# Splitting w2 and the activations into high and rest parts in the full expert blocks behind tails

## The chip, the cores and the metric

One Trainium2 chip; the kernel runs on one core. The metric is device time in microseconds (us) of one execution; less is better. The engines are TensorE (PE: matmuls; PEld: its weight loads), VectorE (DVE), ScalarE (ACT), GpSimd (POOL) and SyncE (SP, which here only issues DMA transfers).

## What is computed

One layer of an encoder: a projection, an RWKV-7 scan and a differential attention, an output projection with routing, a mixture of experts, and a gated embedding. The change touches the mixture of experts alone. Each of 1024 tokens goes to 4 of 32 experts, and an expert computes for its tokens:

```python
hcat = x_blk @ w1[e] + b1[e]                      # 1024 -> 2048
glu = jnp.minimum(hcat[:, :D_FF], SWIGLU_LIMIT)
lin = jnp.clip(hcat[:, D_FF:], -SWIGLU_LIMIT, SWIGLU_LIMIT)
act = glu * jax.nn.sigmoid(SWIGLU_ALPHA * glu) * (lin + 1.0)
return (act @ w2[e] + b2[e]).astype(jnp.float32)  # 1024 -> 1024
```

All inputs and the output are float32.

## The kernel before

The layer runs in stages, one behind the other: projection, scan, attention, mixing and routing, then `expert_rows` (the experts) and `finish`. In `expert_rows` an expert's tokens are cut into one full block of 128 rows and, if it has more than 128 tokens, one or more tails of 32 rows. Experts with tails come first, in a loop in which the tails run ahead of the full block (`blocks`, `tail`, `full`); then the experts without tails (`full_alone`).

The weights of an expert lie in six SBUF slots of 128x(8x512) float32: `w[0]` to `w[3]` hold w1's columns (`W1_SLOTS` = 4), `w[4]` and `w[5]` the two halves of w2's columns. SP loads a slot for the next expert, with its bias rows, as soon as the semaphore `used[c]` says that the full block has read it; it goes through the slots in order.

A product of w1 in a full block is made of three products in fp32r, a float32 form that TensorE streams faster. The operands are split for it: ScalarE casts a slot to its high part (`high`, L1561, two halves of 128x2048, into `w_high[c]`), and VectorE subtracts to get the rest (`rest`, L1644), written over the slot itself, whose place `w_rest[c]` shares. The rows x are split likewise (`copy_x`, L1555 and L1630 to L1637). TensorE then sums high x high, rest x high, high x rest into a PSUM bank `hc[c]`. Behind tails (`product` with `halves`, L1819 to L1824) it starts a slot when half of its high part is there, and takes the high part's 16 matmuls first, then the 8 of the rest.

The product of w2 (`part` inside `full`, L1863) takes w2 and the activations `aT` in float32 as they are; a float32 matmul runs as two instructions.

The order in a full block is written out by hand for each engine:

- TensorE (`full`): products of slots 0 to 2; transposes of the first half of the activations into `tp[0]`; product of slot 3; transposes of the next rows (`turn_x`, into `tp[1]` and `tp[0]`); the w2 products of the first half of the activations, all of slot 4 and 3 of 4 of slot 5; a wait for `act1` and for `copy_x`; transposes of the second half into `tp[1]`; the rest of slot 5's first half; a wait for `act_copied`; the second half of slots 4 and 5.
- VectorE (`full`): rests of slots 0 to 2; `half(0)` (glu0, lin0, mul0, act0); rest of slot 3; `half(1)`; `copy_x` for the next rows; `low_columns` (the output's copy out of `hc[4]`).
- ScalarE (`full`): high parts of slots 0 to 3 with sigmoid 0 ahead of the last; copy of the first half of `aT` (`copy_act`, L1570); sigmoid 1; `copy_x`; copy of the second half; `store` (the output's other half and its two DMA transfers).
- POOL: the gather of the next rows (`fetch`), released by `turn_x`.

A tail (`tail`) reads w1 and w2 in float32 from the slots (L1839, L1856); ahead of its w2 product it waits for slots 4 and 5 to be loaded. It runs ahead of its expert's full block, so the slots are still whole there.

Of the kernel before, what the change touches and what calls it, by code (L numbers as in the profile page):

```python
# [8 lines left out]
F32R = mybir.dt.float32r  # L9
# [6 lines left out]
P = 128  # L16
T, D = 1024, 1024
NT = T // P
ND = D // P
HALF = 512  # L20
# [1345 lines left out]
def expert_rows(nc, k, m, row_of, row_token, chosen, placed, counted, there, token, scattered, x_at, w1, w2, w_gate, biases, yb, w, w_high, w_rest):  # L1366
# [22 lines left out]
    with ExitStack() as ctx:  # L1389
# [22 lines left out]
        x_tail = sb("xtail", [P, ND, TAIL])  # L1412
        glu = [sb(f"glu{h}", [P, HALF]) for h in range(2)]
        lin = [sb(f"lin{h}", [P, HALF]) for h in range(2)]
        sig = sb("sig", [P, HALF])
        act_t = sb("actt", [P, D_FF])
        aT = sb("aTt", [P, ND, P])
        yo = sb("yo", [P, D])
        yo_tail = sb("yo_tail", [P, 2 * P])
# [13 lines left out]
        table_set = sem("sigmoid_set")  # L1433
        plan_made, counts_made = sem("p_made"), sem("p_counts")
        dves, x_rest, high_made, rest_made = sem("e_dves"), sem("x_rest"), sem("high_made"), sem("rest_made")
        tail_made, table_made, table_step = sem("x_tail_made"), sem("table_made"), sem("table_step")
# [115 lines left out]
        def _(act):  # L1552
# [28 lines left out]
            def tail(n, i, t, b):  # L1581
# [4 lines left out]
                act.sem_inc(y_high, 1)  # L1586

            def full(n, i):
                for c in range(W1_SLOTS):
                    act.wait_ge(used[c], n)  # L1590
                    high(c, i)
                    if c == 2:
                        sigmoid(0, n, P)
                copy_act(0, n)
                sigmoid(1, n, P)
                copy_x(n + 1)
                copy_act(1, n)
                store(n, i)
# [27 lines left out]
        def _(dve):  # L1626
# [13 lines left out]
            def rest(c, i):  # L1640

                for h in range(2):
                    dve.wait_ge(high_made, i * PARTS_OF_W + c * 2 + h + 1)
                    nc.vector.tensor_tensor(part_of(w_rest[c], h), part_of(w[c], h), part_of(w_high[c], h), ALU.subtract  # L1644
                                            ).then_inc(rest_made, 1)

            def multiplied(line, h, n, rows):
                line(f"mul{h}", nc.vector.scalar_tensor_tensor(out=lin[h][0:rows, :], in0=lin[h][0:rows, :], scalar=1.0,
                                                               in1=glu[h][0:rows, :], op0=ALU.add, op1=ALU.mult))
                dve.wait_ge(sigmoid_done, n * 2 + 1 + h)  # L1650
                line(f"act{h}", nc.vector.tensor_tensor(act_t[0:rows, h * HALF:(h + 1) * HALF], lin[h][0:rows, :],
                                                        sig[0:rows, :], ALU.mult))
# [32 lines left out]
            def full(n, i):  # L1685
                line = Line(dve, dves, V, n)
                for c in range(W1_SLOTS - 1):
                    rest(c, i)
                half(0, line, n)
                rest(W1_SLOTS - 1, i)  # L1690
                half(1, line, n)
                copy_x(n + 1)
                low_columns(n)
# [93 lines left out]
        def _(pe):  # L1787
# [40 lines left out]
            def tail(n, i, t, b):  # L1828
# [29 lines left out]
                for c in (4, 5):  # L1858
                    ends[c].then_inc(used[c], 1)

            def full(n, i, halves=True):
                def part(c, q):
# [8 lines left out]
                product(W1_SLOTS - 1, i, halves)  # L1871
                pe.wait_ge(act_copied, n * 2 + 1)
                turn_x(n + 1)
                for c in (4, 5):
                    pe.wait_ge(w_loaded[c], i * 32 + 32)
                    bias_row(hc[c][:], c)
# [864 lines left out]
def build_layer(nc, x, p, norm_mix_g, w_in, rw_mu, rw_w0, rw_w2, rw_a0, rw_a2, rw_g2, rw_k_k, rw_k_a, rw_r_k,  # L2741
# [20 lines left out]
    with ExitStack() as ctx:  # L2762
# [39 lines left out]
        with ExitStack() as late:  # L2802
            sb = lambda name, shape, dt=F32: late.enter_context(nc.sbuf_tensor(name, shape, dt))
            w, w_rest = [], []
            for c in range(SLOTS):
                at = (nc.sbuf_base + 31) // 32 * 32
                w.append(sb(f"wslot{c}", [P, ND, HALF]))
                if c < W1_SLOTS:

                    w_rest.append(nc.alloc_sbuf_tensor_at(f"wrest{c}", [P, ND, HALF], F32R, offset=at))  # L2810
            w_high = [sb(f"whigh{c}", [P, ND, HALF], F32R) for c in range(W1_SLOTS)]
# [24 lines left out]
```

## Time and profile before

| What | Value |
|---|---|
| Median of three runs | 3330.2 us (3326.13 to 3335.16) |
| The profiled execution | 3329.16 us, span 3327.6 us |
| Ahead of the experts (0 to 1561 us) | TensorE busy 1316 us, VectorE 877 us |
| Experts with tails (1561 to 2482 us) | TensorE busy 859 us, VectorE 489 us, ScalarE 319 us |
| Experts without tails (2482 to 3178 us) | TensorE busy 696 us, VectorE 446 us, ScalarE 311 us |
| `finish` (3178 us to the end) | TensorE busy 103 us, VectorE 78 us |

All rows but the first are of one profiled execution. Its span runs from the first to the last instruction; what the execution takes beyond that lies around the program. The busy time of an engine is the time in which at least one of its instructions runs; a matmul's end is modelled, and matmuls overlap, so that the distance between the starts of two says more than the length of one.

### The profile page before, as it was taken

What the parts mean: (1) busy time and instruction counts of PE and PEld (TensorE: products, weight loads), DVE (VectorE), ACT (ScalarE), POOL (GpSimd) and SP (SyncE); (2) the same over time, 40 slices, a digit from 0 to 9 for tenths busy, and PEclk for the clock granted to TensorE, in tenths of its full rate; (3) what the DMA queues carried; (4) which work ended last, traced back from release to release, by engine and by line L of the source; (5) the groups of instructions that cost most, each with busy time, mean ns of one, the idle gap of its engine ahead of it and who ended that gap; (6) DMA issues with size and microseconds to landing.
All of it is one profiled execution on the core that took longest, in us unless ns stands there. A gap on an engine that the chain in (4) does not pass through costs nothing. (4 is left out here: it accounts for less than half of the span.)

```text
span 3327.6 us, 64228 instructions
## 1 busy us (share of the span) xinstructions
PE 2974.3 (89%) x23674; PEld 2085.8 (63%) x23675; DVE 1890.6 (57%) x2603; ACT 1288.7 (39%) x1789; POOL 446.7 (13%) x598
## 2 busy tenths in 40 slices
PE   6999969999996888693999999999989999999968
PEld 4877758888885665581555544545556666666646
DVE  4578634444443577673645544646566666666665
ACT  3343323333332676351323332323344444444421
POOL 2324212221221000022001001100000000000030
PEclk8999989999997899795999999999999999999989
DMA  5233423232333200546676765776769999999964
GB/s 167 63 129 116 174 90 118 90 96 89 106 104 116 90 26 13 163 102 177 244 248 218 260 234 180 255 254 211 256 243 322 337 335 335 335 336 335 336 254 145
DMA packets 370088, 641.18 MB, mean 193 GB/s; under 512 B 42092, under 2 KB 121656, under 8 KB 368952
## 3 DMA queue, kind: packets, MB, share of 16 engines
q1 hardware_dynamic: 323048, 523.40, 44.9%
q10 hardware_dynamic: 21536, 65.02, 5.6%
q0 software_dynamic: 25424, 51.70, 4.9%
q8 instruction: 49, 0.80, 0.1%
q14 instruction: 31, 0.25, 0.0%
HBM read 530.66 MB, written 109.33 MB: 192 GB/s over the span
## 5 line engine op out<-in xcount | busy, mean ns | idle before, releaser
L1644 DVE TENSOR_TENSOR wrest<-wslot,whigh 128x2048 fp32r<-128x2048 f32 x264 | 586.7, 2283 | 10.8 <-ACT whigh L1561 10.0
L1561 ACT CAST whigh<-wslot 128x2048 fp32r<-128x2048 f32 x264 | 483.7, 1900 | 1.4 <-issue 1.4
L1863 PE MATMUL hc<-wslot,aTt 128*128 128x512 f32 x1024 | 455.9, 598 | 0.0
L1863 PEld LDWEIGHTS hc<-wslot,aTt 128*128 128x128 f32 x1024 | 186.8, 190 | 233.1 <-issue 212.6
L1811 PE MATMUL hc<-whigh,xparts 128*128 128x512 f32 x544 | 223.7, 411 | 0.0
L1812 PE MATMUL hc<-wrest,xparts 128*128 128x512 f32 x544 | 216.5, 398 | 0.0
L1813 PE MATMUL hc<-whigh,xparts 128*128 128x512 f32 x544 | 216.2, 397 | 0.0
L258 ACT COPY N<-pb 128x256 f32<-128x256 f32 x288 | 107.3, 373 | 267.7 <-PE pb L384 248.4
L1565 ACT ACTIVATE sig<-glu 128x512 f32<-128x512 f32 (+1 forms) x80 | 50.6, 632 | 401.1 <-DVE glu L1656 341.1
L1819 PE MATMUL hc<-whigh,xparts 128*128 128x512 f32 x480 | 196.4, 409 | 0.0
L1820 PE MATMUL hc<-whigh,xparts 128*128 128x512 f32 x480 | 190.2, 396 | 0.0
L2684 PE MATMUL zp<-u_high,winh 128*128 128x512 f32 x432 | 173.6, 402 | 10.2 <-DVE winr L2496 10.2
L1658 DVE TENSOR_SCALAR lin<-hc 128x512 f32<-128x512 f32 x64 | 44.2, 691 | 224.2 <-PE hc L1813 175.9
L328 DVE TENSOR_TENSOR X<-pb,X 128x256 f32<-128x256 f32 x160 | 67.9, 424 | 182.5 <-PE pb L384 178.8
L2684 PE MATMUL zp<-u_high,winr 128*128 128x512 f32 x432 | 169.2, 392 | 0.0
L2684 PE MATMUL zp<-u_rest,winh 128*128 128x512 f32 x432 | 169.2, 392 | 0.0
L1570 ACT COPY aTt<-etp 128x512 f32<-128x512 f32 x64 | 37.5, 587 | 329.1 <-PE etp L1790 329.1
L1509 POOL DMA_DIRECT2D gidx<-row_token x49 | 27.8, 568 | 847.7 <-issue 847.7
L1824 PE MATMUL hc<-wrest,xparts 128*128 128x512 f32 x480 | 125.9, 399 | 1.7
L1811 PEld LDWEIGHTS hc<-whigh,xparts 128*128 128x128 f32 x544 | 103.0, 189 | 37.7 <-issue 15.6
L1813 PEld LDWEIGHTS hc<-whigh,xparts 128*128 128x128 f32 x544 | 103.0, 189 | 25.0
L384 PE MATMUL pb<-X,N 64*64 64x64 f32 x2560 | 106.5, 222 | 13.0 <-DVE X L328 11.2
(414 smaller groups left out, 5736.5 us busy)
## 6 DMA issues: line engine op xcount, KB each, us to landing
wslot<-in_w SPq DMA_DIRECT2D x192, 2048.0 KB
expert_out<-zeros ACTq DMA_DIRECT2D x15, 2048.0 KB, 7.8
scan_ops<-res SPq DMA_DIRECT2D x8, 2048.0 KB, 9.6
opt<-scan_ops SPq DMA_DIRECT2D x64, 256.0 KB, 3.0
expert_out<-yo ACTq DMA_DIRECT2D x64, 256.0 KB, 7.2
win<-in_w_in SPq DMA_DIRECT2D x27, 512.0 KB, 4.2
wslot<-in_w_ple_gate SPq DMA_DIRECT2D x4, 2048.0 KB
expert_out<-zeros ACTq DMA_DIRECT2D x1, 7168.0 KB, 21.2
```

Source lines behind the costliest of these rows:

```text
L258: line(name, nc.scalar.copy(out[:], blocks(ps)))
L384: mm = lambda out, lhsT, rhs, start=True, stop=True: nc.tensor.matmul(out, lhsT, rhs, start=start, stop=stop)
L1561: nc.scalar.copy(part_of(w_high[c], h), part_of(w[c], h)).then_inc(high_made, 1)
L1644: nc.vector.tensor_tensor(part_of(w_rest[c], h), part_of(w[c], h), part_of(w_high[c], h), ALU.subtract).then_inc(rest_made, 1)
L1811: nc.tensor.matmul(hc[c][:], x[:, HIGH, q, :], w_high[c][:, q, :], start=False, stop=False)
L1812: nc.tensor.matmul(hc[c][:], x[:, HIGH, q, :], w_rest[c][:, q, :], start=False, stop=False)
L1813: last = nc.tensor.matmul(hc[c][:], x[:, REST, q, :], w_high[c][:, q, :], start=False, stop=(q == ND - 1))
L1819: nc.tensor.matmul(hc[c][:], x[:, HIGH, q, :], w_high[c][:, q, :], start=False, stop=False)
L1820: nc.tensor.matmul(hc[c][:], x[:, REST, q, :], w_high[c][:, q, :], start=False, stop=False)
L1824: last = nc.tensor.matmul(hc[c][:], x[:, HIGH, q, :], w_rest[c][:, q, :], start=False, stop=(q == ND - 1))
L1863: return nc.tensor.matmul(hc[c][:], aT[:, q, :], w[c][:, q, :], start=False, stop=(q == ND - 1))
L2684: last = nc.tensor.matmul(zp[q % 2][:, half], a[s][:, kt, :], b[:, kt, half], start=(kt == 0 and n == 0), stop=(kt == ND - 1 and n == 2))
```

## The change

In full blocks behind tails the w2 product, too, is made of three fp32r products. Full blocks of experts without tails, and all tails, are as before.

- ScalarE: `high2` casts slots 4 and 5 into `w_high[0]` and `w_high[1]`, which w1's products of this block have released. `high_act` casts the transposed activations into `aT_high`, which lies where `aT` lies, in place of `copy_act`. The new order is high2(4), first half of the activations, high2(5), sigmoid 1, `copy_x`, second half, store.
- VectorE: `rest2` writes w2's rests over slots 4 and 5 (`w_rest` now has six places). `rest_act` writes the rests of the activations into `aT_rest[h]`, which lies where `glu[h]` lies. The new order behind the rest of slot 3 is rest2(4) first half, rest_act(0), rest2(4) second half, `half(1)`, rest2(5) first half, rest_act(1), rest2(5) second half, `copy_x`, `low_columns`.
- TensorE: `second` takes the place of the float32 products: by_high and by_rest for slot 4 and by_high for slot 5 with the first half of the activations, then the second transposes, now into `hc[0]`, then the rest of slot 5's first half, a wait for rest_act(1), and the second halves, slot 4 ahead of slot 5. There is a new wait ahead of `turn_x`, for rest_act(0); the wait for `copy_x` ahead of the second transposes is gone.

```diff
--- before.py
+++ after.py
@@ -1410,11 +1410,17 @@
         xg = sb("xg", [P, D])
         x = nc.alloc_sbuf_tensor_at("xparts", [P, 2, ND, P], F32R, offset=x_at)
         x_tail = sb("xtail", [P, ND, TAIL])
-        glu = [sb(f"glu{h}", [P, HALF]) for h in range(2)]
+        glu, aT_rest = [], []
+        for h in range(2):
+            at = (nc.sbuf_base + 31) // 32 * 32
+            glu.append(sb(f"glu{h}", [P, HALF]))
+            aT_rest.append(nc.alloc_sbuf_tensor_at(f"aTrest{h}", [P, Q, P], F32R, offset=at))
         lin = [sb(f"lin{h}", [P, HALF]) for h in range(2)]
         sig = sb("sig", [P, HALF])
         act_t = sb("actt", [P, D_FF])
+        aT_at = (nc.sbuf_base + 31) // 32 * 32
         aT = sb("aTt", [P, ND, P])
+        aT_high = nc.alloc_sbuf_tensor_at("aThigh", [P, ND, P], F32R, offset=aT_at)
         yo = sb("yo", [P, D])
         yo_tail = sb("yo_tail", [P, 2 * P])
         set_by = sb("set_by", [P, 1])
@@ -1432,6 +1438,7 @@
         passed_pe, tail_stored = sem("pe_passed"), sem("tail_out")
         table_set = sem("sigmoid_set")
         plan_made, counts_made = sem("p_made"), sem("p_counts")
+        high2_made, rest2_made, act_rest = sem("high2_made"), sem("rest2_made"), sem("act_rest")
         dves, x_rest, high_made, rest_made = sem("e_dves"), sem("x_rest"), sem("high_made"), sem("rest_made")
         tail_made, table_made, table_step = sem("x_tail_made"), sem("table_made"), sem("table_step")
         V = Steps("glu0 lin0 mul0 act0 glu1 lin1 mul1 act1")
@@ -1585,16 +1592,28 @@
                 copy_x(n + 1)
                 act.sem_inc(y_high, 1)
 
+            def high2(c, n, i):
+                act.wait_ge(w_loaded[c], i * 32 + 32)
+                act.wait_ge(used[c - W1_SLOTS], n + 1)
+                for h in range(2):
+                    nc.scalar.copy(part_of(w_high[c - W1_SLOTS], h), part_of(w[c], h)).then_inc(high2_made, 1)
+
+            def high_act(h, n):
+                act.wait_ge(act_turned, n * 2 + 1 + h)
+                nc.scalar.copy(aT_high[:, Q * h:Q * h + Q, :], quad((tp[0], hc[0])[h][:])).then_inc(act_copied, 1)
+
             def full(n, i):
                 for c in range(W1_SLOTS):
                     act.wait_ge(used[c], n)
                     high(c, i)
                     if c == 2:
                         sigmoid(0, n, P)
-                copy_act(0, n)
+                high2(4, n, i)
+                high_act(0, n)
+                high2(5, n, i)
                 sigmoid(1, n, P)
                 copy_x(n + 1)
-                copy_act(1, n)
+                high_act(1, n)
                 store(n, i)
 
             def full_alone(n, i):
@@ -1643,6 +1662,16 @@
                     dve.wait_ge(high_made, i * PARTS_OF_W + c * 2 + h + 1)
                     nc.vector.tensor_tensor(part_of(w_rest[c], h), part_of(w[c], h), part_of(w_high[c], h), ALU.subtract
                                             ).then_inc(rest_made, 1)
+
+            def rest2(c, h, i):
+                dve.wait_ge(high2_made, i * 4 + (c - W1_SLOTS) * 2 + h + 1)
+                nc.vector.tensor_tensor(part_of(w_rest[c], h), part_of(w[c], h), part_of(w_high[c - W1_SLOTS], h),
+                                        ALU.subtract).then_inc(rest2_made, 1)
+
+            def rest_act(h, n, i):
+                dve.wait_ge(act_copied, n * 2 + 1 + h)
+                nc.vector.tensor_tensor(aT_rest[h][:], quad((tp[0], hc[0])[h][:]),
+                                        aT_high[:, Q * h:Q * h + Q, :], ALU.subtract).then_inc(act_rest, 1)
 
             def multiplied(line, h, n, rows):
                 line(f"mul{h}", nc.vector.scalar_tensor_tensor(out=lin[h][0:rows, :], in0=lin[h][0:rows, :], scalar=1.0,
@@ -1688,7 +1717,13 @@
                     rest(c, i)
                 half(0, line, n)
                 rest(W1_SLOTS - 1, i)
+                rest2(4, 0, i)
+                rest_act(0, n, i)
+                rest2(4, 1, i)
                 half(1, line, n)
+                rest2(5, 0, i)
+                rest_act(1, n, i)
+                rest2(5, 1, i)
                 copy_x(n + 1)
                 low_columns(n)
 
@@ -1858,6 +1893,38 @@
                 for c in (4, 5):
                     ends[c].then_inc(used[c], 1)
 
+            def second(n, i):
+
+                first, last = range(Q), range(Q, ND)
+
+                def by_high(c, part):
+                    pe.wait_ge(high2_made, i * 4 + (c - W1_SLOTS) * 2 + part[0] // Q + 1)
+                    for q in part:
+                        nc.tensor.matmul(hc[c][:], aT_high[:, q, :], w_high[c - W1_SLOTS][:, q, :], start=False, stop=False)
+                        nc.tensor.matmul(hc[c][:], aT_rest[q // Q][:, q % Q, :], w_high[c - W1_SLOTS][:, q, :], start=False, stop=False)
+
+                def by_rest(c, part):
+                    pe.wait_ge(rest2_made, i * 4 + (c - W1_SLOTS) * 2 + part[0] // Q + 1)
+                    for q in part:
+                        end = nc.tensor.matmul(hc[c][:], aT_high[:, q, :], w_rest[c][:, q, :], start=False,
+                                               stop=(q == ND - 1))
+                    return end
+
+                for c in (4, 5):
+                    pe.wait_ge(w_loaded[c], i * 32 + 32)
+                    bias_row(hc[c][:], c)
+                by_high(4, first)
+                by_rest(4, first)
+                by_high(5, first)
+                pe.wait_ge(dves, V("act1", n))
+                turn(hc[0], act_t, 1).then_inc(act_turned, 1)
+                by_rest(5, first)
+                pe.wait_ge(act_rest, i * 2 + 2)
+                by_high(4, last)
+                by_rest(4, last).then_inc(used[4], 1)
+                by_high(5, last)
+                by_rest(5, last).then_inc(used[5], 1)
+
             def full(n, i, halves=True):
                 def part(c, q):
                     return nc.tensor.matmul(hc[c][:], aT[:, q, :], w[c][:, q, :], start=False, stop=(q == ND - 1))
@@ -1870,7 +1937,12 @@
                 turn(tp[0], act_t, 0).then_inc(act_turned, 1)
                 product(W1_SLOTS - 1, i, halves)
                 pe.wait_ge(act_copied, n * 2 + 1)
+                if halves:
+                    pe.wait_ge(act_rest, i * 2 + 1)
                 turn_x(n + 1)
+                if halves:
+                    second(n, i)
+                    return
                 for c in (4, 5):
                     pe.wait_ge(w_loaded[c], i * 32 + 32)
                     bias_row(hc[c][:], c)
@@ -2805,9 +2877,7 @@
             for c in range(SLOTS):
                 at = (nc.sbuf_base + 31) // 32 * 32
                 w.append(sb(f"wslot{c}", [P, ND, HALF]))
-                if c < W1_SLOTS:
-
-                    w_rest.append(nc.alloc_sbuf_tensor_at(f"wrest{c}", [P, ND, HALF], F32R, offset=at))
+                w_rest.append(nc.alloc_sbuf_tensor_at(f"wrest{c}", [P, ND, HALF], F32R, offset=at))
             w_high = [sb(f"whigh{c}", [P, ND, HALF], F32R) for c in range(W1_SLOTS)]
             expert_rows(nc, k, m, row_of, row_token, chosen, placed, counted, there, token, scattered, x_at, w1[0], w2[0], w_ple_gate[0], biases, yb, w, w_high, w_rest)
             finish(nc, k, h1, yb, row_of, gates, e, e_inv, w, w_high, w_rest, x_at, out)
```

## Rows read from the trace of the kernel before

**Rows 1.** Busy microseconds of engines by stretch; then clock, DMA share, GB/s.

```profile
1561.00:2482.00 921.00, 859.18 (x4619) 487.58 (x4619) 489.14 (x509) 318.88 (x278) 85.94 (x96) 0.95 0.67 236
2482.00:3178.00 696.00, 696.00 (x2550) 443.23 (x2549) 446.48 (x377) 311.35 (x242) 37.40 (x32) 1.00 0.90 327
```

**Rows 2.** Costliest groups: busy us, mean ns of one, idle before them.

```profile
L1644 DVE TENSOR_TENSOR wrest<-wslot,whigh 128x2048 fp32r<-128x2048 f32 x264 | 586.7, 2283 | 10.8 <-ACT whigh L1561 10.0
...
L1863 PE MATMUL hc<-wslot,aTt 128*128 128x512 f32 x1024 | 455.9, 598 | 0.0
...
L1863 PEld LDWEIGHTS hc<-wslot,aTt 128*128 128x128 f32 x1024 | 186.8, 190 | 233.1 <-issue 212.6
...
L1824 PE MATMUL hc<-wrest,xparts 128*128 128x512 f32 x480 | 125.9, 399 | 1.7
```

**Rows 3.** Timeline of one block, TensorE: start, us, line, count, [wait].

```profile
2022.04 1.03 PE L1790 MATMUL etp<-ident,xg 128*128 128x128 f32 x8
...
2023.01 0.60 PE L1800 MATMUL hc<-bslot,bones 3*128 3x512 bf16 x2
...
2023.54 6.28 PE L1863 MATMUL hc<-wslot,aTt 128*128 128x512 f32 x14
...
2029.65 0.60 PE L1790 MATMUL etp<-ident,actt 128*128 128x128 f32 x4
...
2030.09 7.97 PE L1863 MATMUL hc<-wslot,aTt 128*128 128x512 f32 x18
...
2037.99 0.39 PE L1800 MATMUL hc<-bslot,bones 3*32 3x512 bf16 x4
...
2048.66 0.66 PE L1790 MATMUL hc<-ident,actt 128*128 128x128 f32 x4 [2.25 <-DVEq L1674]
...
2050.14 0.29 PE L1800 MATMUL hc<-bslot,bones 3*32 3x256 bf16 x4 [0.81 <-DVE aTt L1676]
```

**Rows 4.** The same timeline, TensorE: the rest products of slot 2.

```profile
2013.60 2.03 PE L1824 MATMUL hc<-wrest,xparts 128*128 128x512 f32 x8
```

**Rows 5.** The same timeline, VectorE.

```profile
2014.04 4.49 DVE L1644 TENSOR_TENSOR wrest<-wslot,whigh 128x2048 fp32r<-128x2048 f32 x2 [0.23 <-ACT whigh L1561]
...
2022.31 0.69 DVE L1658 TENSOR_SCALAR lin<-hc 128x512 f32<-128x512 f32 x1 [3.18 <-PE hc L1824]
...
2023.85 0.69 DVE L1651 TENSOR_TENSOR actt<-lin,sig 128x512 f32<-128x512 f32 x1
...
2024.67 0.69 DVE L1630 CAST xparts<-etp 128x512 fp32r<-128x512 f32 x1
...
2026.28 0.68 DVE L1637 TENSOR_TENSOR xparts<-etp,xparts 128x512 fp32r<-128x512 f32 x1
```

**Rows 6.** The same timeline, ScalarE.

```profile
2012.11 3.70 ACT L1561 CAST whigh<-wslot 128x2048 fp32r<-128x2048 f32 x2
...
2030.29 0.59 ACT L1570 COPY aTt<-etp 128x512 f32<-128x512 f32 x1 [6.59 <-PE etp L1790]
```

**Rows 7.** The same timeline, SP's queue: loads of slots 4 and 5.

```profile
2034.80 0.38 SPq L1480 DMA_DIRECT2D wslot<-in_w  x1
...
2038.23 0.38 SPq L1480 DMA_DIRECT2D wslot<-in_w  x1
```

**Rows 8.** Tails: waits for biases, one such tail, its DMA; clock of two.

```profile
PE hc L1800 <- DMA bslot<-biases: 4.5, 4, 1.3
...
2129.99 0.40 PE L1800 MATMUL hc<-bslot,bones 3*32 3x256 bf16 x4 [1.32 <-DMA bslot<-biases]
...
2127.84:2128.34 0.50, 0.32 (x3) 0.32 (x4) 0.12 (x1) 0.50 (x1) 0.00 (x0) 1.00 1.05 410
...
1691.21:1703.21 12.00, 10.64 (x86) 5.92 (x87) 6.07 (x10) 10.35 (x6) 1.40 (x2) 0.72 0.09 30
...
1751.15:1763.15 12.00, 10.64 (x91) 6.70 (x92) 7.32 (x10) 10.36 (x6) 1.98 (x3) 0.86 0.10 33
```

**Rows 9.** Timeline, TensorE: behind the last block of the stage.

```profile
2481.59 0.60 PE L1800 MATMUL hc<-bslot,bones 3*128 3x512 bf16 x1 [8.59 <-DVE wrest L1644]
```

## The prediction

> **What bounds the kernel now.** I first cut the span into stages and asked for each engine's busy time in them [rows 1]. The change touches one stage: the experts with tails, from 1561 to 2482 us. There TensorE is busy in 859 of 921 us, VectorE in 489, ScalarE in 319, and the DMA engines at 0.67. In the next stage (experts without tails) TensorE is busy all of the time and DMA at 0.90; no line of it changes. The groups by line [rows 2] then give counts: 480 matmuls of L1824 at 32 a block make 15 full blocks behind tails; L1863, the w2 product, has 1024, of which these 15 blocks hold 32 each.
>
> I then read one such block in order of time; the others repeat it within about 2 us, but for one with two tails, and times below are this block's. The w2 part runs from 2023.01 (two bias rows) to 2037.99, when the next expert's tail begins: 14.98 us without a wait on TensorE [rows 3]. Its 32 instructions (16 products in float32, each running as two) start 0.43 us apart: 14 fill 2023.54 to 2029.65, 18 fill 2030.09 to 2037.99. So TensorE's own pace sets this stretch, and what shortens it shortens the span, until VectorE, ScalarE or a transfer is late.
>
> **The product itself.** 16 k-tiles x 2 instructions x 0.43 = 13.8 us go; 16 x 3 = 48 fp32r matmuls come. The same shape and type already runs in the w1 products: eight of L1824 take 2.03 us, the last lasting 0.40, so (2.03 - 0.40)/7 = 0.233 us apart [rows 4]. 48 x 0.233 = 11.2 us. The rest of the stretch (bias rows, four transposes, starts: 14.98 - 13.8 = 1.2 us) stays, so 12.4 us would do: **2.5 us less a block, 37 us over 15**, if nobody is late. That is the ceiling.
>
> A page would raise it: the Trainium skill, "TensorE: Matmul & The Clock Gate", section "Back-to-back issue gap", gives N/2.4 + 2.5 ns at full clock, 216 ns for 512 columns; an estimate from that page is 10.4 us for 48 and 0.8 us more saved per block. The trace differs (0.233 us, with a weight load per matmul), and the trace is used.
>
> **The splitting work.** Each block gains four ScalarE casts (high2) and four VectorE subtractions (rest2) of 128x2048, and two VectorE subtractions of 128x512 out of PSUM (rest_act); ScalarE's two copies into aT stay as casts. Prices: 1.85 us a cast in a row (two in 3.70) [rows 6]; 2.21 us a subtraction in a row (two in 4.49, the last 2.28) [rows 2, 5]; 0.68 us for rest_act, from the same form on xparts [rows 5]. By throughput all fits: of a period of 921/15 = 61 us VectorE works 33 and ScalarE 21 [rows 1], and they get 10.2 and 7.4 more. The question is order.
>
> ScalarE: the casts of slot 3 end at 2015.8 [rows 6]. high2(4) waits for w2 (landed an expert earlier; the tail has already used it) and for used[0] (long there), and runs to 2019.5; high_act(0), queued behind it, to 2020.1; high2(5) to 2023.8; sigmoid(1) and copy_x, queued behind that, are held until glu1 comes.
>
> VectorE: rest(3) ends at 2018.5 [rows 5]. Then rest2(4,0) to 2020.8, rest_act(0) to 2021.5, rest2(4,1) to 2023.7, and only now half(1): four steps that before took 2.2 us from lin1 to act1; from 2023.7 they end at about 2026.7 (before: 2024.54 [rows 5]). Then rest2(5,0), to 2029.0.
>
> TensorE has a new wait, act_rest 1, ahead of turn_x, whose first matmul starts at 2022.04 [rows 3]. rest_act(0) ends at 2021.5, so the wait costs nothing by some 0.2 us; behind it are turn_x and the POOL gather of the next rows, needed only 23 us later. If that cover is gone, each 0.1 us late is 1.5 us of the span. From 2023.54: by_high(4) 8 x 0.233, by_rest(4) 4, by_high(5) 8, to 2028.2. act1 (2026.7) is in time by 1.5 us. The second transposes now go to hc[0], which glu0 has freed, so the old wait for copy_x ahead of them goes. Transposes to about 2028.8; by_rest(5) wants rest2(5,0) at 2029.0 plus a semaphore, so 2029.2 to 2030.1.
>
> Now the first real **stall**: act_rest 2. Transposes start about 2028.4; ScalarE's copy follows 0.64 us behind them (2029.65 to 2030.29) and takes 0.59 [rows 3, 6], so 2029.7; rest_act(1), 0.68, ends at 2030.4; TensorE goes on at 2030.6. The 24 matmuls left take 5.6 us plus 0.2: the next tail starts at **2036.5 instead of 2037.99: 1.5 us saved**, so late hand-overs eat 1.0 of the 2.5. Bounds: 0.3 us of stall (ScalarE's and VectorE's queues answer at once) to 1.8 (one of them a further 1.3 us late).
>
> Behind that: rest2(5,1) on VectorE runs to 2032.7 (wanted at 2035.5), copy_x, moved behind it, takes 2.3 us (2024.67 to 2026.96 [rows 5]) to 2035.0, before the tail's start by 1.5 us; low_columns follows. Cost nil; cover gone, the tail would start late one for one. On POOL the gather's issue falls beside busy VectorE; it has about 10 us of slack.
>
> **Slot 5's transfer.** SP loads w2's two slots when used[4] and used[5] fire (2034.80, 2038.23 [rows 7]), and the tail's second product at 2050.14 needs both: 15.3 us after the first issue. The trace shows four tails held by it, 4.5 us in all; in one TensorE waits 1.32 us, where the block read here has 0.81 (on VectorE), and the DMA engines are full until about 1.5 us before it goes on [rows 3, 8]. In the new order used[4] fires 12 x 0.233 = 2.8 us before the block's end instead of 8 x 0.43 = 3.4; it moves ahead by about 1.0 us (2034.7 to 2033.7) where the block's end moves ahead by 1.5. So 0.5 to 0.6 us of the saving meets a transfer with a slack of 0 to 0.6 us. Cost: 0 to 0.6 us a tail; I take 0.4, nearer to the four that wait already, for 14 tails (the last block has none behind it).
>
> **TensorE's clock.** In each tail it falls to 1.2 GHz behind two pauses (2.25 us for act0, then 0.8 to 1.3 us [rows 3, 8]) and rises in the product that follows. Over the same 12 us the mean is 0.86 in nine tails and 0.72 in six (one of each in [rows 8]): a long spell costs up to 12 x 0.14 = 1.7 us more. New periods deal these anew: nine more long ones up to +15 us, none long -10 us. No shift is taken; this goes into the range.
>
> **End of the stage.** TensorE waits 8.59 us there for rests of the next w1 [rows 9]; that chain starts from ScalarE's store, which moves with the block's end, so the gain stays. The stage behind it is TensorE's, too.
>
> **The sum.** 14 x (1.5 - 0.4) + 1.5 = 16.9 us. The profiled execution took 3329.2 us (span 3327.6, 1.6 us around it), so 3312.3; the median of the runs is 1.0 us higher: **3313**. A measurement of this kernel can tell about 0.3%, 10 us, from no change.
>
> **Rivals.** (a) **The hand-overs are hidden.** For: VectorE and ScalarE stand idle when act1's transposes come. Against: transposes, cast and subtraction are a chain with only four matmuls beside it. At a stall of 0.3 us or less and no wait for slot 5, 2.0 to 2.5 us a block: 3293 to 3300.
> (b) **Slot 5 takes the gain.** If in every tail the transfer is last, the span follows used[4], 1.0 us ahead less the old slack (0.3 in the mean) and any longer stall (0.3): 0.4 us a block, 6 us, 3324. For: four tails wait already, with DMA at 1.05 in front of one [rows 8]. Against: the other ten do not. Long clock spells in all tails would come to much the same, 3328.
> (c) **Slower: VectorE becomes the bound.** Place: rest_act(1). If it ends one subtraction (2.22 us) later than worked out, at 2032.6, the block ends 0.7 us later than before, and used[4], hence slot 5, 1.2 us later, of which 0.3 is slack: 0.9 us a block, 3344. It decides from about 1.5 us late. Against: VectorE is worked out idle for 0.7 us ahead of it, and its form has a mean of 2283 ns over 264 [rows 2], with ScalarE's casts beside them.
> (d) **The stretch isn't TensorE's**, and its time comes back as a wait at the tail's start: 3330. In L1863 weight loads are busy 187 us against 456 for matmuls [rows 2], so the array might seem to have room; the matmuls start at one even distance with no wait between them, which speaks against it. Beside this stands the Trainium skill, "Perfetto Trace Analysis", section "Identifying the Most-Contended Engine": TensorE is judged by weight-load busy share, not by matmul busy. By that rule (d) would hold; the even 0.43 us speaks against it here.
>
> **Chances.** Forecast (3303 to 3320) 0.62; (a) 0.10; (b) with the clock's bad deal 0.19; (c) 0.06; (d) 0.03. Faster by over 0.3%: 0.62 + 0.10 = 0.72. Within: 0.19 + 0.03 = 0.22. Slower: 0.06. The range leaves out (c) and the far half of (a): 3298 to 3328.
>
> **What would show it.** Right: 48 matmuls 0.233 us apart in 15 blocks; a stall of about 0.5 us behind the second transposes; bias rows to tail start 13.5 us; more tail waits on the bias slot than four; no wait at turn_x. Wrong: a wait at turn_x or act1 (the order on VectorE was misread), an other spacing of the matmuls, tail waits over 1.3 us everywhere (b), or the tail's first bias row waiting for xparts.

## The result and the profile after

The changed kernel takes 3321.86 us (median of 14 runs, 3318.19 to 3326.46), the one before 3332.59 (14 runs, 3326.13 to 3335.16): a ratio of 0.9971, interval 0.9963 to 0.9978, some 10 us. The sign is the one forecast, and the time lies inside the wide range (3298 to 3328), but outside the forecast's own band (3303 to 3320): 17 us were forecast. The blocks became shorter as foreseen; the price of slot 5's transfer was mis-sized, and one cause of it, the gather, had been put at nothing.

In the profile after (span 3321.2 us), first the stage of the tails, busy us by engine (TensorE, its weight loads, VectorE, ScalarE, POOL), clock, DMA share, GB/s, to be read against [rows 1]:

```profile
1567.53:2477.09 909.56, 822.47 (x4859) 530.40 (x4859) 638.83 (x599) 423.35 (x338) 114.33 (x95) 0.95 0.67 239
```

Its groups by line (busy us, mean ns of one, idle before), against [rows 2]:

```profile
L1930 PE MATMUL hc<-wslot,aTt 128*128 128x512 f32 x544 | 242.2, 598 | 0.0
...
L1668 DVE TENSOR_TENSOR wrest<-wslot,whigh 128x2048 fp32r<-128x2048 f32 x60 | 137.1, 2285 | 1.8
L1519 POOL DMA_INDIRECT xg<-ffn_in,gidx x49 | 104.3, 2129 | 230.3 <-DMA gidx<-row_token 225.9
```

The 480 float32 instructions are gone (1024 to 544), the 60 subtractions cost what a row of before gave, and the stage, from its first tail to the wait behind its last block, takes 909.6 us in place of 920.4 (2481.59 [rows 9] less 1561.17). These 10.8 us are as much as the medians differ by; the two spans differ by 6.4 only, because the stages ahead, which the change does not touch, took 6.4 us longer in this execution (and those behind it 1.9 less). The last line is the one that I had not looked at: in the kernel before it reads

```profile
L1512 POOL DMA_INDIRECT xg<-ffn_in,gidx x49 | 75.1, 1532 | 231.7 <-DMA gidx<-row_token 227.4 <-issue 4.4
```

The same block on TensorE after the change, as in [rows 3]:

```profile
2023.23 1.03 PE L1825 MATMUL etp<-ident,xg 128*128 128x128 f32 x8
2024.20 0.60 PE L1835 MATMUL hc<-bslot,bones 3*128 3x512 bf16 x2
2024.73 0.50 PE L1903 MATMUL hc<-whigh,aThigh 128*128 128x512 f32 x1
2025.07 0.39 PE L1904 MATMUL hc<-whigh,aTrest 128*128 128x512 f32 x1
2025.30 0.39 PE L1903 MATMUL hc<-whigh,aThigh 128*128 128x512 f32 x1
...
2029.41 0.60 PE L1825 MATMUL hc<-ident,actt 128*128 128x128 f32 x4
2030.06 1.20 PE L1909 MATMUL hc<-wrest,aThigh 128*128 128x512 f32 x4
2031.48 0.50 PE L1903 MATMUL hc<-whigh,aThigh 128*128 128x512 f32 x1 [0.22 <-DVE aTrest L1673]
...
2036.12 1.07 PE L1909 MATMUL hc<-wrest,aThigh 128*128 128x512 f32 x4
2037.12 0.40 PE L1835 MATMUL hc<-bslot,bones 3*32 3x512 bf16 x4
...
2047.80 0.66 PE L1825 MATMUL hc<-ident,actt 128*128 128x128 f32 x4 [2.25 <-DVEq L1703]
2050.97 0.40 PE L1835 MATMUL hc<-bslot,bones 3*32 3x256 bf16 x4 [2.52 <-DMA bslot<-biases]
```

No wait at the rows' transposes, none for act1, matmuls 0.23 us apart, and short stalls behind the second transposes: some 0.2 us until rest2(5,0) ends at 2030.01, then 0.5 us for act_rest. The w2 part, from its bias rows to the tail, takes 12.92 us where it took 14.98: **2.06 us saved**. The loss is in the last line. From the tail's start to its second product (here 2037.12 to 2050.97) there are now 13.85 us; before, 2037.99 to 2050.14, 12.15. TensorE's waits over the stage (us in all, times, longest), against the first of [rows 8]:

```profile
PE hc L1835 <- DMA bslot<-biases: 33.3, 14, 2.7
```

All 14 tails that run right behind a full block wait for slot 5's transfer, for 33.3 us, where four waited for 4.5. What held the transfer up stands on POOL, VectorE and SP of the same block:

```profile
2031.71 2.70 POOL L1519 DMA_INDIRECT xg<-ffn_in,gidx  x1 [5.46 <-DMA gidx<-row_token]
...
2026.90 0.69 DVE L1680 TENSOR_TENSOR actt<-lin,sig 128x512 f32<-128x512 f32 x1
2027.72 2.29 DVE L1668 TENSOR_TENSOR wrest<-wslot,whigh 128x2048 fp32r<-128x2048 f32 x1
2030.66 0.69 DVE L1673 TENSOR_TENSOR aTrest<-hc,aThigh 128x512 fp32r<-128x512 f32 x1 [0.65 <-ACT aThigh L1603]
2031.27 2.28 DVE L1668 TENSOR_TENSOR wrest<-wslot,whigh 128x2048 fp32r<-128x2048 f32 x1
...
2034.64 0.38 SPq L1487 DMA_DIRECT2D wslot<-in_w  x1
...
2037.36 0.38 SPq L1487 DMA_DIRECT2D wslot<-in_w  x1
```

Before, the gather of the next rows was issued in 0.99 us, and its data moved ahead of slot 4's load (2034.80 [rows 7]); after, the issue lies beside rest2(5,1), takes 2.70 us to 2034.41, and the DMA engines stand still until slot 4's load is queued, too. POOL of the kernel before:

```profile
2030.56 0.99 POOL L1512 DMA_INDIRECT xg<-ffn_in,gidx  x1 [5.50 <-DMA gidx<-row_token]
```

Its DMA (the last two numbers of a stretch are DMA share and GB/s) carries the rows ahead of slot 4's load:

```profile
2033.50:2034.00 0.50, 0.50 (x2) 0.19 (x1) 0.00 (x0) 0.00 (x0) 0.00 (x0) 1.00 1.05 434
2034.00:2034.50 0.50, 0.50 (x3) 0.23 (x2) 0.00 (x0) 0.00 (x0) 0.00 (x0) 1.00 0.33 131
```

In the changed kernel the same stretches, and the next two, read:

```profile
2033.50:2034.00 0.50, 0.50 (x4) 0.42 (x3) 0.50 (x2) 0.00 (x0) 0.50 (x1) 1.00 0.00 0
2034.00:2034.50 0.50, 0.50 (x4) 0.42 (x3) 0.50 (x3) 0.00 (x0) 0.41 (x1) 1.00 0.00 0
2034.50:2035.00 0.50, 0.50 (x4) 0.38 (x3) 0.50 (x2) 0.00 (x0) 0.00 (x0) 1.00 0.00 0
2035.00:2035.50 0.50, 0.50 (x4) 0.42 (x3) 0.50 (x2) 0.00 (x0) 0.00 (x0) 1.00 1.14 164
```

So the gather and 4 MB of weights share one stream (**theory G**). Beside it, slot 4's load now leaves 2.48 us ahead of the tail (2034.64 to 2037.12) where it left 3.19 (**theory R**, the release).

### The profile page after: what moved, and what is told of

Its sections match the earlier page's. It is cut to its first block and busy times, and to the rows that moved or that the text cites. A ratio compares the mean times of both kernels' runs of the same rounds, so it can differ in the third digit from the quotient of the medians.

```text
span 3321.2 us, 65008 instructions
## 1 busy us (share of the span) xinstructions
PE 2939.3 (88%) x23914; PEld 2128.8 (64%) x23915; DVE 2040.9 (61%) x2693; ACT 1393.5 (42%) x1849; POOL 475.9 (14%) x598
## 5 line engine op out<-in xcount | busy, mean ns | idle before, releaser
L1663 DVE TENSOR_TENSOR wrest<-wslot,whigh 128x2048 fp32r<-128x2048 f32 x264 | 586.9, 2286 | 9.0 <-ACT whigh L1568 8.2
L1930 PE MATMUL hc<-wslot,aTt 128*128 128x512 f32 x544 | 242.2, 598 | 0.0
L1930 PEld LDWEIGHTS hc<-wslot,aTt 128*128 128x128 f32 x544 | 99.2, 190 | 123.8 <-issue 112.9
L1668 DVE TENSOR_TENSOR wrest<-wslot,whigh 128x2048 fp32r<-128x2048 f32 x60 | 137.1, 2285 | 1.8
L1519 POOL DMA_INDIRECT xg<-ffn_in,gidx x49 | 104.3, 2129 | 230.3 <-DMA gidx<-row_token 225.9
L1846 PEld LDWEIGHTS hc<-whigh,xparts 128*128 128x128 f32 x544 | 102.9, 189 | 37.6 <-issue 15.6
L1835 PE MATMUL hc<-bslot,bones 3*128 3x512 bf16 (+2 forms) x320 | 81.4, 385 | 45.2 <-DMA bslot<-biases 33.3
```

The lines of the kernel that those rows point to most:

```text
L1846: nc.tensor.matmul(hc[c][:], x[:, HIGH, q, :], w_high[c][:, q, :], start=False, stop=False)
L1930: return nc.tensor.matmul(hc[c][:], aT[:, q, :], w[c][:, q, :], start=False, stop=(q == ND - 1))
```

## The experiments

All go by the same distances of the timeline, worked out from starts of TensorE's rows: w2's bias rows to the tail (a); tail to its second product (b, mean of 14, the first tail and the double one left out); second product to the next block's first bias row (c, mean of 15); first tail of the stage to its last (d). They are of one profiled execution each, which in 7 was the fastest of its five and in 5 the slowest of its four; the medians are of 4 to 14 runs, and each ratio goes by runs of the kernel before made alongside (medians 3331.95 to 3332.59).

| kernel | a | b | c | d | us, median | ratio to before |
|---|---|---|---|---|---|---|
| before | 14.98 | 12.19 | 5.93 | 853.0 | 3332.59 | |
| after | 12.94 | 13.81 | 5.66 | 842.6 | 3321.86 | 0.9971 (0.9963 to 0.9978) |
| 1 copy_x first | 14.94 | 13.23 | 4.95 | 852.3 | 3331.16 | 0.9995 (0.9986 to 1.0004) |
| 2 early index | 12.94 | 12.99 | 5.86 | 834.8 | 3312.78 | 0.9941 (0.9927 to 0.9954) |
| 3 before, busy VectorE | 14.98 | 12.24 | 5.87 | 852.7 | 3330.78 | 1.0000 (0.9991 to 1.0009) |
| 4 before, early index | 14.98 | 12.30 | 5.83 | 853.6 | 3332.82 | 1.0003 (0.9994 to 1.0013) |
| 5 early release | 13.12 | 12.83 | 5.86 | 834.2 | 3312.63 | 0.9935 (0.9921 to 0.9949) |
| 6 early transposes, index | 12.45 | 13.00 | 6.26 | 833.2 | 3309.76 | 0.9935 (0.9922 to 0.9948) |
| 7 early release, index | 13.11 | 12.41 | 5.93 | 829.2 | 3312.38 | 0.9945 (0.9932 to 0.9958) |
| 8 before, late wait | 15.83 | 12.18 | 5.93 | 863.3 | 3345.33 | 1.0037 (1.0024 to 1.0050) |
| 9 = 7, pauses filled | 13.11 | 12.06 | 3.81 | 795.8 | 3271.32 | 0.9819 (0.9799 to 0.9838) |
| 10 after, filled | 12.94 | 13.79 | 5.26 | 837.9 | 3315.17 | 0.9947 (0.9929 to 0.9964) |
| 11 before, filled | 14.98 | 12.19 | 3.81 | 824.3 | 3302.81 | 0.9913 (0.9893 to 0.9933) |

**The gather, and a step of its own kind.** Experiment 1 moves one subtraction of the changed kernel:

```diff
                 rest_act(1, n, i)
-                rest2(5, 1, i)
                 copy_x(n + 1)
+                rest2(5, 1, i)
                 low_columns(n)
```

> The changed kernel with one step moved: VectorE's last subtraction, rest2(5,1), behind copy_x. Theory G (the gather): in the changed kernel POOL's issue of the gather starts at 2031.7 beside rest2(5,1), whose operands both lie in SBUF, and lasts 2.7 us instead of 1.0, so the gather's 0.5 MB fall into the stream of slots 4 and 5 and slot 5 lands late. With copy_x (operands from PSUM) at that place the issue should last about 1.0 us again, the gather's data move before slot 4's, tail waits for slot 5 fall from 2.4 to about 1.4 us, and the time falls by 14 x 1.0 = 14 us to about 3308. Theory U (slot 4's release alone: 12 short matmuls ahead of the block's end instead of 8 long ones): no change, 3322; waits stay at 2.4 us.

```profile
2035.24 0.99 POOL L1519 DMA_INDIRECT xg<-ffn_in,gidx  x1 [5.39 <-DMA gidx<-row_token]
...
2037.07 2.28 DVE L1668 TENSOR_TENSOR wrest<-wslot,whigh 128x2048 fp32r<-128x2048 f32 x1
...
2039.77 1.07 PE L1909 MATMUL hc<-wrest,aThigh 128*128 128x512 f32 x4
2042.73 0.40 PE L1835 MATMUL hc<-bslot,bones 3*32 3x512 bf16 x4 [1.90 <-issue]
```

Beside copy_x, which reads PSUM, the gather's issue is back at 0.99 us, and no tail waits for the transfer; as the tails start 2.0 us later, too, the missing wait does not decide for G by itself. And in place of the 3308 that G promised, the kernel is 9 us slower than after: TensorE stands idle ahead of each tail, for nothing that the profile shows, and goes on 3.38 us after the last subtraction ended (2039.35). Theory **Q**: behind the last wait of a block TensorE's sequencer needs that long to turn to the next part of the expert loop; where the last wait is early, this is hidden. Experiment 8 puts only a late wait into the kernel before:

```diff
                     for q in range(Q, ND):
+                        if halves and c == 5 and q == ND - 1:
+                            pe.wait_ge(y_low, n + 1)
                         end = part(c, q)
```

> The kernel before with one wait more on TensorE: ahead of the last product of a block it waits for y_low, the copy of slot 4's output, which ends at about 2035.5 where that product starts at 2037.0. Theory Q (TensorE's sequencer runs ahead of its queue, and the turn of the expert loop costs it about 3.2 us behind the last wait of a block; in e1_copy_x_first this lies bare, because the last subtraction ends late): the next tail starts 3.2 us behind y_low, at 2038.7 instead of 2038.0, 0.7 us later in each of 15 blocks, and the clock falls in some: 10 us slower or more, 3343 to 3360. Rival: a wait that is fulfilled before its matmul's turn costs nothing, 3332.

```profile
2045.37 0.69 DVE L1664 COPY yo<-hc 128x512 f32<-128x512 f32 x1 [7.80 <-PE hc L1863]
...
2049.42 0.40 PE L1800 MATMUL hc<-bslot,bones 3*32 3x512 bf16 x4 [0.75 <-issue]
```

The copy waited for ends at 2046.06, and the tail starts 3.36 us later: 0.84 us a block, 12.6 over 15, and the medians differ by 12.7. What the profile shows is idle time that nobody ends; that it is the sequencer's turn is inferred from the two distances, 3.36 and 3.38 us, which agree. The changed kernel is just clear of it: its last wait is for rest2(5,1), which ends at 2033.55, 3.57 us ahead of the tail.

Experiment 2 leaves TensorE's and VectorE's order alone and loads the gather's index a block earlier, so that the gather is issued as soon as the rows are transposed; experiment 4 is the same edit in the kernel before (shown for the full block; `tail` is edited alike, and `load_idx` and `fetch` are the two halves of the old `fetch`):

```diff
...
             def full(n, i):
+                pool.wait_ge(gathered, n * 16 + 16)
+                pool.sem_inc(passed, 1)
+                load_idx(begin(i + 1))
                 pool.wait_ge(x_turned, n * 2 + 2)
-                fetch(n + 1, begin(i + 1))
+                fetch(n + 1)
...
```

> The changed kernel; POOL loads the row indices of the next gather one block earlier (as soon as the gather before has landed), so that the gather can be issued right behind turn_x, at about 2024.5 instead of 2031.7. Theory G: the gather is out of the stream of slots 4 and 5 altogether; tail waits fall from 2.4 to about 1.2 us or less; 3303 to 3308. Theory U: 3322, waits as they are.

> The kernel before with the early index load alone. Theory G: its gather already moved ahead of slot 4's data, so little is to be had: the excess of the four tails that wait, 0 to 4 us; 3328 to 3332. If the gather's place mattered in any kernel alike: as much as in the changed kernel, 14 us or more.

```profile
2018.57 0.98 POOL L1521 DMA_INDIRECT xg<-ffn_in,gidx  x1 [9.00 <-PE etp L1834]
...
2043.40 0.40 PE L1844 MATMUL hc<-bslot,bones 3*32 3x256 bf16 x4 [1.06 <-DMA bslot<-biases]
```

The gather out of the way, (b) falls by 0.82 us and the time by 9; in the kernel before, whose gather was out of the way, the time stays (nine of its tails wait, 9.5 us in all). Theory G holds, for about half of the loss. The transfers say the same: from slot 4's load to the second product of a tail that waits for it there are 16.1 to 16.5 us in the changed kernel, 15.2 to 15.7 in 2, and 15.4 to 16.0 in before and 4. Experiment 3 tried to make the loss in the kernel before, with idle work on VectorE:

```diff
+                dve.wait_ge(used[2], n + 1)
+                for c, h in ((0, 0), (0, 1), (1, 0)):
+                    nc.vector.tensor_tensor(part_of(w_high[c], h), part_of(w_high[2], 0), part_of(w_high[2], 1),
+                                            ALU.subtract)
```

> The kernel before (w2 in float32, nothing of the change) with three further subtractions of 128x2048, both operands in SBUF, on VectorE between copy_x and low_columns, where it was idle; their results are not used. They end by 2033.8 and nobody waits for them but the copy of slot 4's output, released at 2034.7. Theory G: POOL's gather issue stretches from 1.0 to about 3 us, the gather's data fall into slot 4's and 5's stream, tail waits rise by about 1 us: 14 us slower, about 3345. Theory U: no change, 3332.

It stretched the issue only to 1.75 us (at 2031.32), still ahead of slot 4's load. Eight tails waited, 7.8 us in all, (b) grew by 0.05, and the time did not move: too weak an edit to decide, and no evidence for G (4 has as many waits with its gather far away). The trace shows why it was weak: the issue ends 0.86 us behind the subtraction beside which it began, here the second of the three, which ends at 2032.20. In the changed kernel rest2(5,1) ends at 2033.55 and the issue at 2034.41, again 0.86 us later. Wherever such a subtraction ran when a gather of the stage was issued, the distance is 0.85 to 0.89 us, and it was so in the kernel before, in the gathers that tails issue:

```profile
2005.13 2.28 POOL L1512 DMA_INDIRECT xg<-ffn_in,gidx  x1 [3.91 <-DMA gidx<-row_token]
...
2004.25 4.48 DVE L1644 TENSOR_TENSOR wrest<-wslot,whigh 128x2048 fp32r<-128x2048 f32 x2
```

The first of these two subtractions ends at 2006.53, the issue at 2007.41. These rows could have priced the gather's issue ahead of the change.

**The release.** Experiment 5 keeps the gather where it is and makes slot 4's products end earlier; 6 moves the transposes alone, with the early index; 7 has 5's order with the early index.

```diff
-                by_high(5, first)
                 pe.wait_ge(dves, V("act1", n))
                 turn(hc[0], act_t, 1).then_inc(act_turned, 1)
-                by_rest(5, first)
+                by_high(5, first)
                 pe.wait_ge(act_rest, i * 2 + 2)
                 by_high(4, last)
                 by_rest(4, last).then_inc(used[4], 1)
+                by_rest(5, first)
```

> The changed kernel with TensorE's order in the second half changed, the gather left where it is: the second transposes ahead of by_high(5, first), and by_rest(5, first) behind slot 4's last matmul, so that used[4] fires 16 short matmuls ahead of the block's end instead of 12, and earlier. Theory R (the tail's second product follows slot 4's release by a fixed transfer time, 16.1 to 16.5 us in the changed kernel, whatever the block's end does): release about 0.8 us earlier, so 14 x 0.8 = 11 us less than the changed kernel: 3310; block end about as before, tail waits down to 1.6 us. Rival H (the hand-overs ahead of the second half set the time): the block's end and the span stay, 3322.

> The early index load of e2_early_index, and the second transposes ahead of by_high(5, first); by_rest(5, first) stays ahead of slot 4's second half. The chain of transposes, cast and subtraction then lies beside 12 matmuls instead of 4, so the stall of 0.5 us goes; block end 0.5 us and used[4] 0.6 us earlier. Theory R: with the transfer time of 15.2 to 15.7 us of e2_early_index, 14 x 0.6 = 8 us less than e2_early_index: about 3304.

> e5_early_release with the early index load. Theory R: used[4] 0.9 us earlier than in e2_early_index, the wait for slot 5 near its floor of 0.7 us (there VectorE is last), 14 x 0.9 = 12 us less than e2_early_index: about 3300. Rival: TensorE stands still at act_rest 2 without by_rest(5, first) beside it, and the block's end comes later by what the release gains: 3312.

Experiment 5, SP's queue and TensorE:

```profile
2030.23 0.38 SPq L1487 DMA_DIRECT2D wslot<-in_w  x1
...
2033.61 0.40 PE L1835 MATMUL hc<-bslot,bones 3*32 3x512 bf16 x4
...
2046.33 0.40 PE L1835 MATMUL hc<-bslot,bones 3*32 3x256 bf16 x4 [0.93 <-DMA bslot<-biases]
```

Slot 4's load leaves 3.38 us ahead of the tail, and (b) falls by 0.98 us, with the gather's issue still at 2.0 to 2.3 us and the transfer as long as in the changed kernel (16.1 to 16.5 us from slot 4's load to the second product): R holds as well. With both (7) no tail waits for the transfer: (b) is 12.41. Each repair alone buys 9 us, and the two together no more than either: the median of 7 is 3312.38 where 3300 was expected. 6, for which 3304 was expected, has 3309.76, and its runs (3304.30 to 3315.19) overlap with those of 2 (3307.72 to 3313.99). The tails tell why. From the fourth on they start 57.9 to 58.0 us apart in 7 (but around the double one), and much the same in 2, 5 and 6 (57.7 to 58.3), though their (a) and (b) differ by up to 0.7 and 0.6 us: what is won ahead of the second product is lost in (c). Experiment 7, second products of two tails:

```profile
1639.05 3.66 PE L1900 MATMUL hc<-wslot,aTt 128*32 128x256 f32 x64
...
2039.37 1.10 PE L1834 MATMUL hc<-ident,actt 128*128 128x128 f32 x4 [2.25 <-DVEq L1712]
2041.16 0.40 PE L1844 MATMUL hc<-bslot,bones 3*32 3x256 bf16 x4 [0.68 <-DVE aTt L1714]
2041.49 5.98 PE L1900 MATMUL hc<-wslot,aTt 128*32 128x256 f32 x64
```

The later one's stretch, with the granted clock as its last number but two:

```profile
2041.50:2047.40 5.90, 5.90 (x68) 2.68 (x64) 1.70 (x5) 0.00 (x0) 0.00 (x0) 0.60 0.00 0
```

The same 64 matmuls take 3.66 us in a tail where the clock stayed at 2.4 GHz, and 5.98 at a mean of 0.60 of it, part of the time at 1.2 GHz, behind pauses of 2.25 and 0.68 us (theory **C**). The tail that kept the clock had pauses of 2.25 and 0.82 us, so a pause of that size does not cost it each time; without a fill it was lost in 14 of the 15 tails ahead of a full block in 7, and in all 15 of before. Experiments 9, 10 and 11 fill these pauses, in 7, in after and in before, with 20 transposes that nobody reads:

```diff
+            def fill(count):
+                for _ in range(count):
+                    nc.tensor.transpose(hc[1][:, 0:P], k.ident[:], k.ident[:])
...
                 turn_x(n + 1)
+                fill(16)
                 pe.wait_ge(dves, V("act0", n))
                 turn(hc[2], act_t, 0).then_inc(act_turned, 2)
+                fill(4)
```

> The version with the early release and the early index load, with 20 added transposes of the identity into hc[1], which nobody reads, in each tail: 16 behind turn_x (a transpose of 128x128 takes 0.13 us, so some 2.1 us of the 2.25 us wait for the activations) and 4 behind the turn of the activations (0.5 of the 0.68 us wait). Theory C: without them these two pauses, with no transfer to wait for, let the granted clock fall to half speed, so that the tail's second product takes 5.98 us and not the 3.66 us of the one tail that ran it at full clock; the distance from that product's start to the next block's first product falls from about 6.2 to 3.8 us, the span from one tail to the next from 58.0 to about 55.6, and the time from 3312 by 14 x 2.4 = 34 us to about 3279. Rival (the 58.0 us from tail to tail, seen in four versions, is set by the stream of weights, which fills the queue that period): a wait for transfers takes the place of the slow product, and the time stays within 6 us of 3312.

> The changed kernel with the same 20 added transposes in each tail and nothing else. Here the tail's second product waits 1.9 to 2.7 us for slot 5's transfer, of which the fill covers 0.5. By theory C together with the theory of the transfer the remaining pause of about 2 us lies in 13.8 us as before, and only what the clock gives back can show: if the first pause alone is what lets it fall, the second product takes 3.7 in place of 5.3 to 6.8 us and the time falls by some 14 x 2 = 28 us to 3294; if the remaining pause is enough, it stays within 6 us of 3322. If the transfer theory is wrong and the wait belongs to the pause itself, the wait goes with the fill and the time is near 3275.

> The kernel before with the same 20 added transposes in each tail. Theory C: its pauses of 2.25 and 0.7 us cost it the clock too, its second product and what follows take 5.4 to 6.8 us, mean 6.0, and at full clock 3.8: 14 x 2.2 = 31 us less, 3301, provided that slot 5's transfer, which has no wait in most of its tails, still lands in time. Rival (weights set the period): within 6 us of 3332.

Experiment 9, a tail's second product on TensorE:

```profile
2021.37 0.66 PE L1834 MATMUL hc<-ident,actt 128*128 128x128 f32 x4 [0.51 <-DVEq L1712]
2021.87 0.60 PE L1840 MATMUL hc<-ident 128*128 128x128 f32 x4
2022.71 0.29 PE L1848 MATMUL hc<-bslot,bones 3*32 3x256 bf16 x4 [0.25 <-DVE aTt L1714]
2022.93 3.66 PE L1906 MATMUL hc<-wslot,aTt 128*32 128x256 f32 x64
```

The clock over that product:

```profile
2022.90:2026.50 3.60, 3.60 (x68) 1.98 (x64) 1.85 (x5) 0.00 (x0) 0.00 (x0) 1.00 0.00 0
```

In 9 the clock is 1.00 over every tail's second product, (c) is 3.81 us in each of the 15, and the time falls by 41 us to **3271.32, the fastest of all**, 1.8% under the kernel before. In 11 it falls by 30. The rival, weights that set the period of 58.0 us, is out: the period in 9 is 55.2. In 10 the wait for the transfer stays (28.3 us in 14 tails), the clock still falls behind it in most, and only 7 us come: the fill does not take the place of the repair. Set beside 11, that turns the verdict on the change: with the pauses filled in both kernels, the change without repairs is 12.4 us slower than the kernel before (3315.17 against 3302.81). With them, change and repairs are worth 31.5 us (3302.81 to 3271.32), near the 15 x (14.98 - 13.11) = 28 that the shorter blocks give.

## Why the prediction missed

- **The ceiling and what runs where: as predicted.** 48 products 0.23 us apart, subtractions of 2.28 us, VectorE's order (rest_act(0) at 2021.84, ahead of turn_x by 0.7 us; act1 in time), no stall but the short ones at rest2(5,0) and act_rest 2. The formula from which the prediction estimated 0.8 us more (the Trainium skill, "TensorE: Matmul & The Clock Gate", section "Back-to-back issue gap") is the gap of a matmul by itself. The trace differs from its 216 ns, as 0.23 us lie between the starts of the 48 products.
- **That stall: a little too dear.** I took 1.0 us off the ceiling of 2.5; with start-up it was 0.5, and a block saved 2.05 and not 1.5, which is where rival (a) had it (2.0 to 2.5). Over 15 that is +8 us in favour, and it hid part of the miss in the next step.
- **Slot 5's transfer: the step that failed.** I priced it at 0.4 us a tail, bounds 0 to 0.6; measured are 13.81 - 12.19 = 1.62, 14 x 1.62 = 22.7 us of the 30.8 that the blocks gave. Half of that is the release, nearly as I had it: slot 4's load leaves 2.48 us ahead of the tail in place of 3.19, 0.71 us nearer where I worked out 0.5 to 0.6. But the old slack, which I took at up to 0.6 us and at 0.3 in the mean, was next to nothing: with the gather taken out (2), 0.80 us of the loss stay. The other half I had put at nothing: the sentence that "the gather's issue falls beside busy VectorE; it has about 10 us of slack" asked only when the rows are wanted, not whose stream its data would fall into. Experiment 2 takes the gather out (0.82 us back), 5 the late release (0.98), 7 both (1.40). The prediction's own sign for this, tail waits over 1.3 us everywhere, is there: 1.88 to 2.72 us.
- A rule bears on that sentence: the Trainium skill, "SBUF — State Buffer", section "SBUF: two separate sides", says that GpSimd shares a port pair with VectorE as an exclusive lock. It names operations with two SBUF inputs among those that take it, these only against a GpSimd operation that reads SBUF. Of VectorE's 2-port performance modes it warns that a DMA issued by GpSimd meanwhile waits for its descriptors while the DMA engines idle. The trace shows that picture beside rest2, whose two inputs are in SBUF: 2.70 us, ending 0.86 us behind the subtraction, with DMA at 0.00, against 0.99 beside copy_x, which reads PSUM. No run here separates that port from anything else that a subtraction does.
- **Rival (b)** had the place and the net price: every tail held by the transfer, 0.4 us kept a block; 2.05 - 1.62 = 0.43 was measured. It had 3324. That its 0.4 came out is luck in the terms: it had the load leave 1.0 us earlier and lose 0.6 of that to slack and stall, where the load left 1.34 us earlier (2.05 - 0.71) and the gather, which (b) does not have, took some 0.8 back.
- **The clock: no shift, as taken.** (c) is 5.93 before and 5.66 after, 4 us over 15. But as a constant cost it was worth far more than the change itself (experiment 11), and it swallowed what the repairs won. **Rivals (c) and (d)** fell: no operation on VectorE was late by more than 0.2 us, and the shorter matmuls did shorten the block.

## What to carry to other kernels

When an edit fills an engine's idle time, list the DMAs that are issued beside it, and ask of each which stream its data will fall into, not only when they are wanted. A transfer with half a microsecond of slack is a term of the sum with its own bounds; here it was set by how far ahead of the block's end the slot is released, and by what else the stream carries. Fill short pauses of TensorE ahead of a long product before tuning what stands around them, and keep a block's last wait ahead of its end by more than the idle time that follows such a wait, 3.4 us here.

## What was not expected of the hardware

- Idle time behind TensorE's last wait of a block, put down to the turn of the loop: 3.36 and 3.38 us, bare where that wait is late (experiments 8 and 1).
- A gather's issue on POOL that begins beside a 128x2048 subtraction with both inputs in SBUF ends 0.85 to 0.89 us behind it, alike in before, after, 3 and 5.
- Pauses of 2.25 and 0.68 us cost the clock in nearly every tail, 30 us over the kernel before; 20 transposes that nobody reads bring them back.
- SP's issue of slot 5's small bias load, right behind the two weight loads, took 2.87 us in the changed kernel's block and 0.44 before. It came after both weight loads were out, and it does not set the wait: in the 14 blocks it took 1.6 to 3.1 us, and the second product came 13.80 us behind the tail's start where it took 1.63 and 13.85 where it took 2.87. What holds it up stays open.
